# Attention: the four weighings of a pair of heads in one row, in place of four places

**Trace summary.** The page is one execution under the profiler, slowest core; times in us unless marked ns, Lnnn a source line. Parts: engine busy times, 40 slices in busy tenths (PEclk is TensorE's granted clock), DMA queues, the critical chain, the costliest instruction groups (busy, mean ns, idle before and its releaser), DMA issues. The chain is left out here.

```text
span 3758.5 us, 53507 instructions
## 1 busy us (share of the span) xinstructions
PE 3689.7 (98%) x20942; PEld 3125.5 (83%) x20942; DVE 2676.5 (71%) x3819; ACT 1633.0 (43%) x2467; POOL 69.2 (2%) x66
## 2 busy tenths in 40 slices
PE   9999999999999999999999999999999999999998
PEld 7998874988998898786598899875888988888886
DVE  8874776668884887576676887576768873568873
ACT  5552431544552454242254455357344542344441
POOL 0000000000000000000000000040000000000000
PEclk9999999999999999999999999999999999999999
DMA  3222220012222232322001222311323432323422
GB/s 137 102 95 94 99 90 1 1 46 99 102 96 94 102 111 88 110 82 76 0 1 66 92 102 98 106 54 38 115 98 119 135 103 89 114 83 118 138 92 81
DMA packets 58143, 326.03 MB, mean 87 GB/s; under 512 B 7038, under 2 KB 7872, under 8 KB 29700
## 3 DMA queue, kind: packets, MB, share of 16 engines
q1 hardware_dynamic: 54180, 316.61, 23.9%
q0 software_dynamic: 3808, 7.34, 1.2%
HBM read 319.66 MB, written 2.10 MB: 86 GB/s over the span
## 5 line engine op out<-in xcount | busy, mean ns | idle before, releaser
L149 PE MATMUL bank<-hidden_hi,w_hi 128*128 128x512 f32 (+1 forms) x2000 | 711.5, 356 | 7.2 <-PEq L87 6.1
L150 PE MATMUL bank<-hidden_lo,w_hi 128*128 128x512 f32 (+1 forms) x2000 | 707.5, 354 | 0.0
L151 PE MATMUL bank<-hidden_hi,w_lo 128*128 128x512 f32 (+1 forms) x2000 | 707.4, 354 | 0.0
L284 ACT ACTIVATE w_hi<-w_raw 128x2048 fp32r<-128x2048 f32 (+1 forms) x188 | 308.4, 1640 | 561.0 <-PE bank L151 515.5
L289 DVE TENSOR_TENSOR w_lo<-w_raw,w_hi 128x2048 fp32r<-128x2048 f32 (+1 forms) x188 | 366.5, 1949 | 258.6 <-ACT w_hi L284 256.7
L149 PEld LDWEIGHTS bank<-hidden_hi,w_hi 128*128 128x128 f32 x2000 | 379.7, 190 | 72.7 <-issue 16.6
L151 PEld LDWEIGHTS bank<-hidden_hi,w_lo 128*128 128x128 f32 x2000 | 379.4, 190 | 52.5
L150 PEld LDWEIGHTS bank<-hidden_lo,w_hi 128*128 128x128 f32 x2000 | 379.8, 190 | 51.4 <-issue 0.2
L149 PE MATMUL bank<-ffn_act_hi,w_hi 128*128 128x512 f32 x704 | 273.9, 389 | 0.0
L150 PE MATMUL bank<-ffn_act_lo,w_hi 128*128 128x512 f32 x704 | 273.9, 389 | 0.0
L151 PE MATMUL bank<-ffn_act_hi,w_lo 128*128 128x512 f32 x704 | 273.9, 389 | 0.0
(11 more groups left out here) (588 smaller groups left out, 8534.3 us busy)
## 6 DMA issues: line engine op xcount, KB each, us to landing
w_raw<-in_w_gu SPq DMA_DIRECT2D x131, 1024.0 KB, 4.8
w_raw<-in_w_down SPq DMA_DIRECT2D x96, 704.0 KB, 4.0
w_raw<-in_w_in SPq DMA_DIRECT2D x28, 1024.0 KB, 4.8
w_raw<-in_w_xattn SPq DMA_DIRECT2D x24, 1024.0 KB, 4.7
w_raw<-in_w_out SPq DMA_DIRECT2D x8, 1024.0 KB, 6.2
w_raw<-in_w_xattn_o SPq DMA_DIRECT2D x8, 1024.0 KB, 4.8
w_raw<-in_w_gu POOLq DMA_DIRECT2D x14, 512.0 KB, 5.6
hyena_dft<-in_c_dft SPq DMA_DIRECT2D x6, 1024.0 KB, 6.9
```

What stands on the lines that cost most here:

```text
L149: nc.tensor.matmul(out, w_hi, x_hi, start=start, stop=False, skip_group_check=on)
L150: nc.tensor.matmul(out, w_hi, x_lo, start=False, stop=False, skip_group_check=on)
L151: return nc.tensor.matmul(out, w_lo, x_hi, start=False, stop=stop, skip_group_check=on)
L284: nc.scalar.activation(self.hi[:, slot, 0:width], self.raw[:, slot, 0:width], ACT.Copy)\
```

**Starting point.**

| what | before |
|---|---|
| median of 3 runs | 3760.72 us (3756.44 to 3762.26) |
| profiled execution, span | 3758.5 us |
| TensorE busy | 3689.7 us (98%) |
| VectorE busy | 2676.5 us (71%) |
| ScalarE busy | 1633.0 us (43%) |
| granted TensorE clock | 9 tenths or more in every slice |
| weighings (L1667) | 128 records, starts from 2520.5 to 2613.6 us |

**Reference program.**

```python
for kv in range(4):                       # each serves a group of 4 query heads
    for g in range(4):
        scores = q[kv, g] @ k[kv].T       # 512 x 512, with d = 64
        p = softmax(scores, axis=-1)
        o[kv, g] = p @ v[kv]              # "the weighing"
x = x + o @ w_o
```

**Modification.** The function that places the weighings now gives all four of pair j after the first half of step 2j + 4. Before, the four of pairs 0 to 6 came one by one, after the second half of step 2j + 3, both halves of step 2j + 4, and the first half of step 2j + 5. The last pair had two after the second half of step 17 and two after the first half of step 18; between those two places TensorE has nothing else to do. The place of the copies out, the banks, the buffers, and the work of every other engine are as before.

```diff
     def weighed_then(i, half):
 
-        if (i, half) == (A_HEADS + 1, 1):
-            return (PAIRS - 1, 0), (PAIRS - 1, 1)
-        if (i, half) == (A_HEADS + 2, 0):
-            return (PAIRS - 1, 2), (PAIRS - 1, 3)
-        j, st = divmod(2 * i + half - 7, TT)
-        return ((j, st),) if 0 <= j < PAIRS - 1 else ()
+        j, late = divmod(i - 4, 2)
+        return tuple((j, st) for st in range(TT)) if half == 0 and late == 0 and 0 <= j < PAIRS else ()
```

**Forecast.** The prediction took TensorE as the bound in about 107 us of attention, busy 11.50 of 11.50 us. Six passes of 14.9 against 13.36 us cost 9 us, giving 3769 us, slower by 0.2%, range 3759 to 3777 us.

**Outcome.** The kernel needs nearly the same time, 0.36% more.

| | before | after |
|---|---|---|
| median | 3759.75 us (3756.44 to 3762.26, 5 runs) | 3773.74 us (3769.82 to 3775.15, 5 runs) |
| ratio of after to before | | 1.0036, interval 1.0025 to 1.0047 |
| profiled execution, span | 3758.5 us | 3773.4 us |

The kernel became slower by 14 us. The attention starts at nearly the same time: its first turn of queries is at 2493.01 us before and 2493.46 us after. From there to the first weight load of the next stage (L309) it is 123.05 us before, to 2616.06, and 138.65 us after, to 2632.11. So 15.6 us were lost in this stretch, and all of the loss lies there; behind it the kernel takes 1.1 us less than before (1141.3 against 1142.4 us).

A forecast was written before the change was run, and what follows sets the result against it.

The forecast's parts named there:

- What TensorE saves in a row: In attention, per pair of heads: a lone weighing costs 1.10 us, each further one 0.86, saving about 0.75 us of TensorE's time.
- What the passes lose: In a two-step attention pass: three half steps run at the score-to-exponential chain's pace, making 14.9 us against 13.36.
- The forecast's 9 us: In attention: the cost of six two-step passes, each 14.9 against 13.36 us.
- What holds the pass: After the second half's exponentials: VectorE makes the correction row and copies the output before the next minimum, 1.80 us.
- The tail: At the end of attention: its last four weighings already stand in a row, so it moves little.
- The other side: In attention: other engines' slack hides the waits, only 21 fewer switches at 0.25 us count, 3755 us; chance of faster 0.12.

**Why the kernel became slower, and where the prediction was right and wrong.**

**The main cause.** TensorE's weighings were the cover of a chain of waits, and in one row they cover it no longer. With one weighing behind each half step, a pass of two steps took 13.36 us and TensorE had no waits in it. With all four in a row it takes 14.75 us, though a row costs TensorE less time of its own: in the odd step behind it and the half step after that, there are 2.3 us between the issue of the correction rows' DMA and the matmul that needs them, and beside them the copy on VectorE, the minimum and the exponential, with too little for TensorE to do: it stands still for 1.57 us. Meanwhile ScalarE and VectorE stand idle behind the row, for 2.51 and 3.13 us. With one of the four weighings put back into the odd step a pass took 13.88 us, 0.87 us less, which is that weighing's whole TensorE time, and the kernel lost 5 us in place of 14. With the row of four left as it is and the two chains behind the correction row loosened, a pass took 13.90 us. About 0.5 us a pass over the 13.36 stayed in both and were not taken apart.

In the profiled execution 14.9 us were lost, 15.6 us of them in the attention and a little won back behind it. The 15.6 us are made up of four parts: 9.0 us of these waits at full clock (7.2 us in five passes at 14.75 us, against 66.57 us before, and 1.8 us up to the first copy, a stretch that holds the first row of four), 3.0 us for two passes that met the low clock, 0.8 us for one pass with a late DMA, and 2.8 us at the end.

**What TensorE saves in a row: right.** The forecast was 0.75 us a pair, from 1.10 us for a lone weighing and 0.86 us for each further one. After the change each row at full clock takes 3.65 us, as the last four did before.

**What the passes lose: right in size.** The forecast counted through the half steps and came to 14.9 us a pass; plain passes take 14.75 us, and the minimum of the odd step starts 1.80 us after the correction row begins, as read from the kernel before. The forecast's 9 us, for six passes, are what the waits at full clock cost.

**What holds the pass: only half seen.** The forecast named one chain, in which VectorE's copy of the output delays the minimum. The DMA that brings the correction rows ends just as late, and the forecast did not have it. That the size came out right all the same is luck: had this DMA ended later, the pass would have been longer by that, as it was once (15.51 us). With the copy moved behind the fourth minimum, the minimum came 1.3 us sooner, but the pass stayed at 14.70 to 14.76 us (four of the five; the fifth met the low clock), with TensorE waiting 1.56 us for the DMA. With the matmul's wait for that DMA taken away and the copy left (the correction then stays out of the result), it stayed at 14.73 to 14.75 us. Only with both did it fall, to 13.90 us. In the trace the two transfers of 2 KB each, issued from SyncE, took 2.3 us from the first issue until TensorE went on (about 1.7 us from the second issue, which starts 0.64 us later), and once 3.1 us (2581.50 to 2584.60), in the pass of 15.51 us; why that one was late stays open. The Trainium skill, page "DMA: Bandwidth & Descriptors", section "Anatomy of one DMA — SWDGE (gpsimd) path", gives a DMA issued from GpSimd a fixed cost of about 2.0 us that does not depend on its size, mostly the confirmation that the data has landed. The times of this trace, of another issuing engine, are of that size.

**The total: a term was missing, TensorE's clock.** The forecast had no term for the clock and took 9 us in all, so 3769 us; measured were 3773.74 us, 14 us above the kernel before. After three of the waits the granted clock fell to 0.50, that is 1.2 GHz. The two passes that met this took 16.25 and 16.30 us, 1.5 us more than a plain one each, 3.0 us together. The third fall was at the end, where the row of four of step 16 took 5.17 us in place of 3.65. With both chains loosened there was no fall once the pipeline was full, and in the kernel before there is none in these passes. The Trainium skill, page "TensorE: Matmul & The Clock Gate", section "What's actually happening", has the array run at 1.2 GHz after it was idle and at 2.4 GHz when it was busy, and says that the window in which this is watched is free-running. The two levels agree with the trace. That equal waits in equal passes are sometimes followed by the low clock and sometimes not (the DMA wait was 1.54 us both at 2569.04 us, with no fall behind it, and at 2599.30 us, with one, and the longest, 2.36 us at 2584.60 us, had none) fits this, and no run here forces the phase.

**The tail: wrong.** The forecast held that it moves little, since its last four weighings stood together before. It moved by 2.8 us (18.90 against 16.10 us). What it overlooked is the pair before the last: its four weighings now stand in a row in step 16, where before there was one in each half, and ScalarE waits 3.52 us behind that row for the next scores, while its exponentials and the split of the next weights are still to come. The low clock had a large part in it: the row ran partly at 0.50 and took 5.17 us, 1.5 us more than a row at full clock. No run takes the two apart, so how the 2.8 us divide between them is not shown.

**The other side.** It would have been faster if the slack of the other engines had hidden the waits; 3755 us was given for that. The busy shares spoke for it (ScalarE 8.87 of 11.50 us, VectorE 7.50), but the passes of 14.75 us say otherwise: a chain that goes round through all the engines is as long as its links, however idle each engine is.

**What to carry to other kernels.**

In a software pipeline, work that depends on nothing recent is the filling for the waits of what does; before it is gathered to save switches (here 0.75 us a pass), add up the round trip that it covered, with DMAs in it, half step by half step. Where two chains end nearly together, removing one shows nothing: take both away before either is called innocent. And look for a place for such work where TensorE would wait anyway: one weighing in four cost nothing there (a whole row was not tried at such a place).

**What the runs showed of the hardware.**

- The granted clock fell to 0.50 after waits of TensorE's weight loads of 1.4 to 1.9 us, in passes in which it was otherwise busy (13.45 of 14.70 us in a plain one), and it did so in some of the equal passes and not in others. A pass with such a fall was 1.5 us longer.
- A weighing alone among other matmuls took 1.10 us of TensorE's time, each further one in a row 0.86 us. So going into the f32 weighings and out again costs about 0.25 us together, an estimate from these two times; which of the two ways it falls on no run shows.
- The DMAs of two rows of 2 KB within the core's memory took 2.3 us from the first issue to the matmul that waits for them in the changed kernel, and 3.1 us in one pass.
